# Page gathers of a hybrid decoder step: dynamic loads on SyncE replaced by indirect DMAs on GpSimd

## The chip, the cores and the metric

One core of one Trainium2 chip runs the whole program in one launch. The metric is the device time of the execution in microseconds; each number for the kernel before is a median of three runs.

## What is computed

One inference step of a two-layer hybrid decoder trunk in fp32, for a prompt of 1024 tokens and for 8 sequences of 4 new tokens ("sample") that have 512 past tokens each. Layer 0 combines retention with sparse attention, layer 1 combines multi-scale pooling with a state-space mixer, and each is followed by a SwiGLU feed-forward. Only layer 0 reads paged memory. Its sparse attention scores every key with a small indexer, takes the best 256 (prompt) or 129 (sample), and attends to those alone:

```python
def indexer_select(qi, wi, ki, qpos, topk):
    s = jax.nn.relu(jnp.einsum('bthd,bsd->bths', qi, ki))
    score = jnp.einsum('bths,bth->bts', s, wi)
    score = jnp.where(jnp.arange(L)[None, None, :] <= qpos[None, :, None], score, -jnp.inf)
    _, idx = lax.top_k(score, topk)

def attend_paged(q, k, v, qi, ki, wi, pool_k, pool_v, pool_ki, page_table, rel_bias):
    ki_past = pool_ki[page_table].reshape(db, n_past, IDX_DIM).astype(f32)
    idx, valid = indexer_select(qi, wi, jnp.concatenate([ki_past, ki], axis=1), qpos, topk)
    k_sel = gather_paged(pool_k, page_table, k, idx)
    v_sel = gather_paged(pool_v, page_table, v, idx)
```

For the samples the past keys, values and indexer keys lie in a pool of 40 pages of 128 tokens. `page_table` (8 x 4, int32) names the four pages of each sequence. So the kernel fetches 32 pages of `cache_kidx` (128 rows of 64 floats: 32 KB each), 32 of `cache_k` and 32 of `cache_v` (128 rows of 512 floats: 256 KB each), all at addresses known only on the chip.

## The kernel before

The kernel is written engine by engine. Each stage is a block with one instruction stream for SyncE (SP, which issues nearly all DMAs), GpSimd (POOL), TensorE (PE), ScalarE (ACT) and VectorE (DVE); semaphores tie the streams, each stream runs in its written order, and a barrier of all engines stands between stages. fp32 matmuls with weights are done as three passes over a rounded high part and a low remainder.

**stage_open** (about 0 to 530 us) normalizes x, projects it with the combined input matrix and scores the indexer. The projection has 63 units n: seven column blocks m of 512 by nine row tiles t (n = 9m + t), each of 24 matmuls (three passes over k = 0..7). The weights of block m are eight tiles of 128x512, numbered 8m + k. SP loads one into a ring of 4 raw slots (`load`, L279), ACT rounds it into `wh` (`high`, L534), POOL subtracts to make `wl` (`low`, L355), and PE uses both. ACT may round tiles k = 4..7 of the next block only when the last row tile of the present block frees their ring slots, so POOL's `low` comes in two bunches: four while the units go by, four just before the block begins. The prompt's scoring is spread over units 10 to 17 (24 pairs). At unit 18 (`PAIR_END`) SP waits for the page table, the scoring, a small DMA and `s_laid`, since the pages are put where the scored queries lay; then for sixteen units it reads two page numbers from SBUF into registers (`page_number`, L1469) and issues two page loads (L339), between its weight loads and output stores. PE turns the pages in units 36 to 43 (`turn_pages`, L408) and waits for all 32 before the first. DVE meanwhile finds each prompt row's 256th best score by a bit search.

**stage_attention_prompt** (about 654 to 750 us) attends for the prompt. In it SP reads the page table, the 32 page numbers, and loads the `cache_k` pages of sequences 0 to 5 into six slots (`HELD` = 6) of `g.pages`, four pages to a slot. POOL does nothing in it.

**stage_attention_sample** (about 751 to 807 us) attends for the samples. PE transposes the keys of sequence b (`turn(b)`, L1694), multiplies them with the queries (`known(b)`, L1701), and after the softmax multiplies the probabilities with the values of b = 0..7 (L1734). SP fetches the other ten groups of four pages, n = 6 to 15: `cache_k` of sequences 6 and 7, then `cache_v` of 0 to 7. Group n goes into the slot of group n - 6 and waits until PE has finished with that: groups 6 to 13 wait for `turn(n - 6)`, groups 14 and 15 for the value products of sequences 0 and 1. The waits, in SP's order:

```python
            for n in range(HELD, 2 * NB):
                before = n - HELD
                if before < NB:
                    sp.wait_ge(turned, H * (before + 1))
                else:
                    sp.wait_ge(made, before - NB + 1)
```

The output projection follows; it starts on POOL with eight plain DMAs (L1818) that reload x.

Of the kernel before, what the change touches and what calls it, by code (L numbers as in the profile page):

```python
# [23 lines left out]
P = 128  # L24
# [9 lines left out]
H = 4  # L34
# [34 lines left out]
def host_constants():  # L69
# [48 lines left out]
    put("head_idx", (head[:, None] == np.arange(IH)[None, :]) * 1.0)  # L118

# [36 lines left out]
def stage_open(g):  # L156
# [28 lines left out]
    table_in, cleared, pages_in = (g.sem(f"ix_{n}") for n in ("table", "cleared", "pages"))  # L185
# [12 lines left out]
    with ExitStack() as st:  # L198
# [10 lines left out]
        table = g.room(st, "ix_tab", [1, NB * NPAGE], I32)  # L209
# [20 lines left out]
        block = st.enter_context(nc.Block())  # L230

# [29 lines left out]
        def _(sp):  # L261
# [46 lines left out]
            with nc.allow_non_contiguous_dma("short rows"):  # L308
                sp.dma_start(table[:, :], g.ins["page_table"].rearrange("(o b) n -> o (b n)", o=1)).then_inc(table_in, 16)
# [17 lines left out]
            for n in range(TILES, UNITS):  # L327
                m, t = n // TILES, n % TILES
                if t < KD and m + 1 < EVEN_TM:
                    load((m + 1) * KD + t)  # L330
                store(n)
                if n == PAIR_END:
                    sp.wait_ge(table_in, 16)
                    sp.wait_ge(scored, len(PAIRS))
                    sp.wait_ge(odd_in, 16)
                    sp.wait_ge(s_laid, 1)
                if PAIR_END <= n < PAIR_END + NB * NPAGE // 2:
                    for p in range(2 * (n - PAIR_END), 2 * (n - PAIR_END) + 2):
                        sp.dma_start(pages[:, p, :], g.ins["cache_kidx"][0][bass.ds(page_number(g, sp, table, p), 1), :, :]  # L339
                                     .rearrange("n p d -> p (n d)")).then_inc(pages_in, 16)  # L340
                if n == TILES + 4:
                    sp.wait_ge(kw_copied, TILES)
                    sp.dma_start(g.outs["kidx_prompt"][0, 0].rearrange("(t p) d -> p t d", p=P), kw[:, 0:SMP, 0:ID]
                                 ).then_inc(kidx_stored, 16)
                    sp.dma_start(g.outs["kidx_sample"][0].rearrange("b t d -> (b t) d"), kw[0:NS, SMP, 0:ID]
                                 ).then_inc(kidx_stored, 16)
# [5 lines left out]
        def _(pool):  # L352
# [14 lines left out]
            for n in range(KD, EVEN_TM * KD):  # L367
                low(n)
            pool.wait_ge(gains_in, 48)
# [482 lines left out]
def build_program(nc, ins, outs, const_dram, place, kept):  # L852
    with ExitStack() as whole:
# [37 lines left out]
        with ExitStack() as even:  # L891
            with ExitStack() as att:
# [9 lines left out]
                with ExitStack() as kv:  # L902
                    g.qt = room(kv, "qt", [P, H, T])
                    g.kt = room(kv, "kt", [P, H, T])
                    g.va = room(kv, "va", [P, TILES, 512])
                    g.hank = room(kv, "hank", [P, H, 256])
                    stage_attention_prep(g)
                    g.pages = room(kv, "pages", [P, HELD, NPAGE, 512])
                    g.table = room(kv, "page_table", [1, NB * NPAGE], I32)
                    stage_attention_prompt(g)  # L910
                    stage_attention_sample(g)
# [555 lines left out]
def page_number(g, sp, table, n):  # L1467

    return sp.value_load(table[0:1, n:n + 1], min_val=0, max_val=g.ins["cache_k"][0].shape[0] - 1)  # L1469


def gather_pages(g, sp, name, b, arrived):

    slot = page_slot(name, b)
    for p in range(NPAGE):
        sp.dma_start(g.pages[:, slot, p, :],
                     g.ins[name][0][bass.ds(g.page_at[b * NPAGE + p], 1), :, :, :].rearrange("n p h d -> p (n h d)")
                     ).then_inc(arrived, 16)


def stage_attention_prompt(g):
# [7 lines left out]
    with ExitStack() as st:  # L1489
# [3 lines left out]
        stat = g.room(st, "at_stat", [P, 3, 4])  # L1493
        block = st.enter_context(nc.Block())
        near_ready, table_in = g.sem("at_near"), g.sem("at_table")
# [6 lines left out]
        @block.sync  # L1502
        def _(sp):
            with nc.allow_non_contiguous_dma("a small table"):
                sp.dma_start(g.table[:, :], g.ins["page_table"].rearrange("(o b) n -> o (b n)", o=1)).then_inc(table_in, 16)
            sp.wait_ge(table_in, 16)
            g.page_at = []
            for b in range(HELD):
                g.page_at += [page_number(g, sp, g.table, b * NPAGE + p) for p in range(NPAGE)]
                gather_pages(g, sp, "cache_k", b, g.k_in[b])  # L1510
            g.page_at += [page_number(g, sp, g.table, n) for n in range(HELD * NPAGE, NB * NPAGE)]
# [128 lines left out]
def stage_attention_sample(g):  # L1640
# [8 lines left out]
    with ExitStack() as st:  # L1649
# [1447 lines left out]
```

## Time and profile before

| | |
|---|---|
| median of 3 runs | 3091.32 us (3090.64 to 3092.32) |
| the profiled execution's own time | 3091.32 us |
| its span, first to last instruction | 3089.5 us |
| TensorE busy | 2830.0 us, 92% |
| VectorE / ScalarE / GpSimd busy | 43% / 23% / 6% |
| mean granted TensorE clock | 0.943 |
| `cache_k`, `cache_v` page loads (SP) | 32 + 32 of 256 KB, 3.3 and 4.7 us to landing |
| `cache_kidx` page loads (SP) | 32 of 32 KB, 1.7 us to landing |

The profile is one execution. Times in it count from the span's first instruction. The busy time of an engine leaves out waits and the issuing of DMAs on SP; POOL's own DMA instructions do appear as busy, since POOL computes their descriptors. "To landing" runs from the issue until the completion semaphore. A group's line number is that of the instruction in the source. A number in brackets after a row is the time that the engine stood idle before it, and what ended that.

### The profile page before, as it was taken

What the parts mean: (1) busy time and instruction counts of PE and PEld (TensorE: products, weight loads), DVE (VectorE), ACT (ScalarE), POOL (GpSimd) and SP (SyncE); (2) the same over time, 40 slices, a digit from 0 to 9 for tenths busy, and PEclk for the clock granted to TensorE, in tenths of its full rate; (3) what the DMA queues carried; (4) which work ended last, traced back from release to release, by engine and by line L of the source; (5) the groups of instructions that cost most, each with busy time, mean ns of one, the idle gap of its engine ahead of it and who ended that gap; (6) DMA issues with size and microseconds to landing.
All of it is one profiled execution on the core that took longest, in us unless ns stands there. A gap on an engine that the chain in (4) does not pass through costs nothing. (4 is left out here: it accounts for less than half of the span.)

```text
span 3089.5 us, 39325 instructions
## 1 busy us (share of the span) xinstructions
PE 2830.0 (92%) x16547; PEld 2596.1 (84%) x16547; DVE 1336.1 (43%) x2004; ACT 698.6 (23%) x1219; POOL 181.5 (6%) x144
## 2 busy tenths in 40 slices
PE   7999998669799999999999799677889999999998
PEld 6866766547689999999999799354889999999997
DVE  5269996364333332233323543475342333223324
ACT  3133231445212111111110322321321111111110
POOL 2101111000001000000000100060010000000000
PEclk9999999879899999999999899766889999999999
DMA  5212222461511112111110111101111112111111
GB/s 173 82 52 73 88 70 71 152 230 48 190 43 40 42 49 55 42 42 42 52 52 14 39 48 30 35 0 31 55 41 48 42 42 59 45 42 42 42 48 64
DMA packets 224266, 189.49 MB, mean 61 GB/s; under 512 B 24368, under 2 KB 174388, under 8 KB 224078
## 3 DMA queue, kind: packets, MB, share of 16 engines
q1 hardware_dynamic: 222565, 181.89, 19.9%
q0 software_dynamic: 1520, 4.97, 0.5%
q8 instruction: 140, 2.29, 0.3%
q14 instruction: 41, 0.33, 0.0%
HBM read 153.21 MB, written 33.50 MB: 60 GB/s over the span
## 5 line engine op out<-in xcount | busy, mean ns | idle before, releaser
L2211 DVE TENSOR_TENSOR xt<-ps,xt 128x1056 f32<-128x1056 f32 x176 | 221.1, 1256 | 205.1 <-PE ps L1995 205.1
L1995 PE MATMUL ps<-ffn_high,f_whG 128*128 128x352 f32 x1056 | 230.2, 326 | 12.7 <-DVE ffn_low L1925 7.8
L1995 PE MATMUL ps<-f_hidh,f_whD 128*128 128x352 f32 x1056 | 229.4, 325 | 9.9 <-DVE f_wlD L2190 9.9
L1995 PE MATMUL ps<-f_hidh,f_wlD 128*128 128x352 f32 x1056 | 229.2, 325 | 0.0
L1995 PE MATMUL ps<-ffn_low,f_whG 128*128 128x352 f32 x1056 | 229.1, 325 | 0.0
L1995 PE MATMUL ps<-ffn_low,f_whU 128*128 128x352 f32 x1056 | 228.7, 324 | 0.0
L1995 PE MATMUL ps<-f_hidl,f_whD 128*128 128x352 f32 x1056 | 228.3, 324 | 0.0
L1995 PE MATMUL ps<-ffn_high,f_whU 128*128 128x352 f32 x1056 | 227.8, 324 | 0.0
L1995 PE MATMUL ps<-ffn_high,f_wlG 128*128 128x352 f32 x1056 | 227.6, 324 | 0.0
L1995 PE MATMUL ps<-ffn_high,f_wlU 128*128 128x352 f32 x1056 | 226.6, 323 | 0.0
L495 PE MATMUL ps<-pe_wh,even_high 128*128 128x512 f32 (+1 forms) x504 | 205.9, 409 | 3.3 <-POOL pe_wl L355 3.0
L497 PE MATMUL ps<-pe_wh,even_low 128*128 128x512 f32 (+1 forms) x504 | 200.8, 398 | 0.0
L496 PE MATMUL ps<-pe_wl,even_high 128*128 128x512 f32 (+1 forms) x504 | 200.4, 398 | 0.0
L1995 PEld LDWEIGHTS ps<-ffn_high,f_whG 128*128 128x128 f32 x1056 | 180.4, 190 | 15.0 <-issue 12.8
L1995 PEld LDWEIGHTS ps<-f_hidh,f_whD 128*128 128x128 f32 x1056 | 181.2, 190 | 11.1 <-DVE f_wlD L2190 11.1
L1995 PEld LDWEIGHTS ps<-f_hidh,f_wlD 128*128 128x128 f32 x1056 | 182.1, 189 | 0.0
L1995 PEld LDWEIGHTS ps<-ffn_low,f_whG 128*128 128x128 f32 x1056 | 181.1, 189 | 0.0
L1995 PEld LDWEIGHTS ps<-ffn_high,f_wlG 128*128 128x128 f32 x1056 | 180.9, 189 | 0.0
L1995 PEld LDWEIGHTS ps<-f_hidl,f_whD 128*128 128x128 f32 x1056 | 180.5, 189 | 0.0
L1995 PEld LDWEIGHTS ps<-ffn_high,f_wlU 128*128 128x128 f32 x1056 | 180.5, 189 | 0.0
L1995 PEld LDWEIGHTS ps<-ffn_low,f_whU 128*128 128x128 f32 x1056 | 179.6, 187 | 0.0
L1995 PEld LDWEIGHTS ps<-ffn_high,f_whU 128*128 128x128 f32 x1056 | 179.4, 188 | 0.0
(499 smaller groups left out, 4304.8 us busy)
## 6 DMA issues: line engine op xcount, KB each, us to landing
pe_w<-in_w_in_even_dram SPq DMA_DIRECT2D x56, 256.0 KB, 2.8
proj<-pe_out SPq DMA_DIRECT2D x56, 256.0 KB, 2.0
ht_even<-in_w_gate_dram SPq DMA_DIRECT2D x22, 512.0 KB, 5.2
ht_even<-in_w_up_dram SPq DMA_DIRECT2D x22, 512.0 KB, 6.4
ht_even<-in_w_down_dram SPq DMA_DIRECT2D x22, 512.0 KB, 4.0
ht_odd<-in_w_gate_dram SPq DMA_DIRECT2D x22, 512.0 KB, 5.2
ht_odd<-in_w_up_dram SPq DMA_DIRECT2D x22, 512.0 KB, 6.4
ht_odd<-in_w_down_dram SPq DMA_DIRECT2D x22, 512.0 KB, 4.0
```

The lines of the kernel that those rows point to most:

```text
L495: pe.matmul(to, high, wh[:, at, :], start=(k == 0), stop=False)
L496: pe.matmul(to, high, wl[:, at, :], start=False, stop=False)
L497: last = pe.matmul(to, low, wh[:, at, :], start=False, stop=(k == KD - 1))
L1995: last = pe.matmul(g.ps[0:out_rows, b0 + c, 0:THIRD], lhs, rhs[:, c * THIRD:(c + 1) * THIRD], start=(first and n == 0), stop=(final and n ...
L2211: dve.tensor_tensor(xv, g.ps[:, 3 * (m % 2):3 * (m % 2) + 3, 0:THIRD], xv, ALU.add).then_inc(added, 1)
```

## The change

All 96 page loads move from SP, which used a page number in a register, to POOL as indirect DMAs: the row of each of the 128 partitions is read from an SBUF tile of row numbers, page * 128 + partition. The page table is loaded broadcast to all partitions, and one POOL operation makes the row numbers from it and a new constant column `page_row` (twice: in stage_open and in stage_attention_prompt). The register reads go. In stage_open POOL takes over SP's waits after its 24th `low` and issues sixteen indirect DMAs after `low(27)` and sixteen after `low(35)`. In the attention stages the groups of four pages keep their order and their waits, on POOL's queue.

```diff
+    put("page_row", i[:, None] * 1.0)
...
-        table = g.room(st, "ix_tab", [1, NB * NPAGE], I32)
+        table = g.room(st, "ix_tab", [P, NB * NPAGE], I32)
+        ids = g.room(st, "ix_ids", [P, NB * NPAGE], I32)
...
-                sp.dma_start(table[:, :], g.ins["page_table"].rearrange("(o b) n -> o (b n)", o=1)).then_inc(table_in, 16)
+                sp.dma_start(table[:, :], g.ins["page_table"].rearrange("b n -> (b n)").partition_broadcast(P)
+                             ).then_inc(table_in, 16)
...
-                if n == PAIR_END:
-                    sp.wait_ge(table_in, 16)
-                    sp.wait_ge(scored, len(PAIRS))
-                    sp.wait_ge(odd_in, 16)
-                    sp.wait_ge(s_laid, 1)
-                if PAIR_END <= n < PAIR_END + NB * NPAGE // 2:
-                    for p in range(2 * (n - PAIR_END), 2 * (n - PAIR_END) + 2):
-                        sp.dma_start(pages[:, p, :], g.ins["cache_kidx"][0][bass.ds(page_number(g, sp, table, p), 1), :, :]
-                                     .rearrange("n p d -> p (n d)")).then_inc(pages_in, 16)
...
             for n in range(KD):
                 low(n)
-            for n in range(KD, EVEN_TM * KD):
+            pool.wait_ge(gains_in, 48)
+            pool.wait_ge(table_in, 16)
+            pool.wait_ge(consts_in, 16)
+            pool.tensor_scalar(ids[:, :], table[:, :], float(PAGE), g.c("page_row"), ALU.mult, ALU.add
+                               ).then_inc(ids_ready, 1)
+            for n in range(KD, 3 * KD):
                 low(n)
-            pool.wait_ge(gains_in, 48)
+            pool.wait_ge(ids_ready, 1)
+            pool.wait_ge(scored, len(PAIRS))
+            pool.wait_ge(odd_in, 16)
+            pool.wait_ge(s_laid, 1)
+            for n in range(3 * KD, EVEN_TM * KD):
+                low(n)
+                if n in (3 * KD + 3, 4 * KD + 3):
+                    first = (n - 3 * KD) // KD * (NB * NPAGE // 2)
+                    for p in range(first, first + NB * NPAGE // 2):
+                        pool.indirect_dma_start(out=pages[:, p, :], out_offset=None, in_=key_rows,
+                                                in_offset=bass.IndirectOffsetOnAxis(ap=ids[:, p:p + 1], axis=0)
+                                                ).then_inc(pages_in, 16)
...
-def gather_pages(g, sp, name, b, arrived):
+def gather_pages(g, pool, name, b, arrived):
 
     slot = page_slot(name, b)
     for p in range(NPAGE):
-        sp.dma_start(g.pages[:, slot, p, :],
-                     g.ins[name][0][bass.ds(g.page_at[b * NPAGE + p], 1), :, :, :].rearrange("n p h d -> p (n h d)")
-                     ).then_inc(arrived, 16)
+        n = b * NPAGE + p
+        pool.indirect_dma_start(out=g.pages[:, slot, p, :], out_offset=None,
+                                in_=g.ins[name][0].rearrange("n p h d -> (n p) (h d)"),
+                                in_offset=bass.IndirectOffsetOnAxis(ap=g.ids[:, n:n + 1], axis=0)
+                                ).then_inc(arrived, 16)
...
+        @block.gpsimd
+        def _(pool):
+
+            pool.wait_ge(table_in, 16)
+            pool.tensor_scalar(g.ids[:, :], table[:, :], float(PAGE), g.c("page_row"), ALU.mult, ALU.add
+                               ).then_inc(ids_ready, 1)
+            pool.wait_ge(ids_ready, 1)
             for b in range(HELD):
-                g.page_at += [page_number(g, sp, g.table, b * NPAGE + p) for p in range(NPAGE)]
-                gather_pages(g, sp, "cache_k", b, g.k_in[b])
+                gather_pages(g, pool, "cache_k", b, g.k_in[b])
...
+        @block.gpsimd
+        def _(pool):
             for n in range(HELD, 2 * NB):
                 before = n - HELD
                 if before < NB:
-                    sp.wait_ge(turned, H * (before + 1))
+                    pool.wait_ge(turned, H * (before + 1))
                 else:
-                    sp.wait_ge(made, before - NB + 1)
+                    pool.wait_ge(made, before - NB + 1)
                 if n < NB:
-                    gather_pages(g, sp, "cache_k", n, k_in[n])
+                    gather_pages(g, pool, "cache_k", n, k_in[n])
                 else:
-                    gather_pages(g, sp, "cache_v", n - NB, v_in[n - NB])
+                    gather_pages(g, pool, "cache_v", n - NB, v_in[n - NB])
```

## Rows read from the trace of the kernel before

**Rows 1.** The page: busy time, share of the span and instructions of each engine.

```profile
PE 2830.0 (92%) x16547; PEld 2596.1 (84%) x16547; DVE 1336.1 (43%) x2004; ACT 698.6 (23%) x1219; POOL 181.5 (6%) x144
```

**Rows 2.** Busy time in 260 to 520 us: PE, PEld, DVE, ACT, POOL, clock, DMA.

```profile
260.00:520.00 260.00, 256.73 (x1105) 192.54 (x1104) 252.17 (x563) 79.34 (x259) 44.56 (x32) 1.00 0.24 75
```

**Rows 3.** The waits of 735 to 830 us: total us, times, longest.

```profile
POOL xt L1818 <- POOLq L932: 193.5, 1, 193.5
...
PE ps L1734 <- DMA pages<-in_cache_v_dram: 3.0, 1, 3.0
```

**Rows 4.** The timeline of the sample stage: start us, us, engine, line, operation.

```profile
753.52 11.16 SPq L1476 DMA_DIRECT2D pages<-in_cache_k_dram  x8
...
758.96 3.68 PE L1694 MATMUL ps<-cst,pages 128*128 128x128 f32 x16
...
764.09 1.97 PE L1694 MATMUL ps<-cst,pages 128*128 128x128 f32 x16
...
778.56 1.96 PE L1694 MATMUL ps<-cst,pages 128*128 128x128 f32 x16
...
785.16 3.47 DVE L1773 MEMSET as_kt<- 128x4096 f32 x1 [0.80 <-issue]
...
792.32 9.11 PE L1734 MATMUL ps<-pages,as_kt 128*32 128x128 f32 x224
...
804.45 1.79 PE L1734 MATMUL ps<-pages,as_kt 128*32 128x128 f32 x32 [3.02 <-DMA pages<-in_cache_v_dram]
```

**Rows 5.** SyncE's last two groups of page loads, timeline from 786 us.

```profile
794.31 3.97 SPq L1476 DMA_DIRECT2D pages<-in_cache_v_dram  x8
```

**Rows 6.** Line 1476, the page loads: duration ns min/median/max; time to landing.

```profile
L1476 SPq DMA_DIRECT2D pages<-in_cache_v_dram x32: 332/333/1188, 766.2 to 797.9; - x32
...
DMA to landing us min/median/max: 2.5/3.9/6.7
```

**Rows 7.** GpSimd's own operations by line: ns min/median/max; landing of L1818's DMAs.

```profile
L1818 POOL DMA_DIRECT2D xt<-xt_spill x8: 527/528/611, 809.4 to 813.1; - x8
...
DMA to landing us min/median/max: 6.3/10.4/14.8
...
L362 POOL DMA_DIRECT2D gain<-in_norm_mix_dram x1: 937/937/937, 2.0 to 2.0; - x1
...
L355 POOL TENSOR_TENSOR pe_wl<-pe_w,pe_wh x56: 1257/1297/2847, 14.3 to 482.5; 128x512 fp32r<-128x512 f32 x56
```

**Rows 8.** GpSimd's timeline around the two places of the index pages.

```profile
289.48 1.30 POOL L355 TENSOR_TENSOR pe_wl<-pe_w,pe_wh 128x512 fp32r<-128x512 f32 x1 [4.27 <-ACT pe_wh L534]
306.16 5.06 POOL L355 TENSOR_TENSOR pe_wl<-pe_w,pe_wh 128x512 fp32r<-128x512 f32 x4 [15.38 <-ACT pe_wh L534]
...
338.53 1.30 POOL L355 TENSOR_TENSOR pe_wl<-pe_w,pe_wh 128x512 fp32r<-128x512 f32 x1 [4.29 <-ACT pe_wh L534]
355.48 5.07 POOL L355 TENSOR_TENSOR pe_wl<-pe_w,pe_wh 128x512 fp32r<-128x512 f32 x4 [15.65 <-ACT pe_wh L534]
```

**Rows 9.** ScalarE evicts units 27 and 28 as soon as PE ends them.

```profile
315.10 0.60 ACT L579 ACTIVATE pe_out<-ps 128x512 f32<-128x512 f32 x1 [2.74 <-PE ps L497]
320.66 0.60 ACT L579 ACTIVATE pe_out<-ps 128x512 f32<-128x512 f32 x1 [4.96 <-PE ps L497]
```

**Rows 10.** PE's timeline: the first page transposes, in unit 36, and the next matmuls.

```profile
362.16 0.60 PE L408 MATMUL ps<-cst,ix_qt 128*64 128x128 f32 x4
362.51 0.48 PE L495 MATMUL ps<-pe_wh,even_high 128*128 128x512 f32 x1
```

**Rows 11.** VectorE beside GpSimd: timeline from 235 us, and line 1866 by duration.

```profile
244.58 2.10 DVE L775 SCALAR_TENSOR_TENSOR score<-ix_relu,ix_kw,score 128x1024 f32<-128x1024 f32 x1
...
257.27 2.65 DVE L775 SCALAR_TENSOR_TENSOR score<-ix_relu,ix_kw,score 128x1024 f32<-128x1024 f32 x2
...
L1866 DVE TENSOR_TENSOR ffn_low<-ht_even,ffn_high x8: 1250/1253/1258, 810.1 to 822.4; 128x1056 fp32r<-128x1056 f32 x8
```

**Rows 12.** The prompt stage, timeline: SyncE's 24 loads and two of VectorE's rows.

```profile
657.51 24.41 SPq L1476 DMA_DIRECT2D pages<-in_cache_k_dram  x24
...
668.62 0.35 DVE L1623 TENSOR_SCALAR at_logits<-at_logits,at_stat 128x256 f32<-128x256 f32 x1
...
670.53 0.35 DVE L1623 TENSOR_SCALAR at_logits<-at_logits,at_stat 128x256 f32<-128x256 f32 x1
```

More of the change, by code:

```diff
@@ L184, in stage_open @@
     chain = g.sem("ix_chain")
-    table_in, cleared, pages_in = (g.sem(f"ix_{n}") for n in ("table", "cleared", "pages"))
+    table_in, ids_ready, cleared, pages_in = (g.sem(f"ix_{n}") for n in ("table", "ids", "cleared", "pages"))
     pages_turned, pages_placed = g.sem("ix_turned"), g.sem("ix_placed")
@@ L230, in stage_open @@
         block = st.enter_context(nc.Block())
+        key_rows = g.ins["cache_kidx"][0].rearrange("n p d -> (n p) d")
         def width(m):
@@ L908, in build_program @@
                     g.pages = room(kv, "pages", [P, HELD, NPAGE, 512])
-                    g.table = room(kv, "page_table", [1, NB * NPAGE], I32)
+                    g.ids = room(kv, "page_rows", [P, NB * NPAGE], I32)
                     stage_attention_prompt(g)
@@ L1464, in page_slot @@
     return (b if name == "cache_k" else NB + b) % HELD
-def page_number(g, sp, table, n):
-    return sp.value_load(table[0:1, n:n + 1], min_val=0, max_val=g.ins["cache_k"][0].shape[0] - 1)
-def gather_pages(g, sp, name, b, arrived):
+def gather_pages(g, pool, name, b, arrived):
     slot = page_slot(name, b)
     for p in range(NPAGE):
-        sp.dma_start(g.pages[:, slot, p, :],
-                     g.ins[name][0][bass.ds(g.page_at[b * NPAGE + p], 1), :, :, :].rearrange("n p h d -> p (n h d)")
-                     ).then_inc(arrived, 16)
+        n = b * NPAGE + p
[3 more added lines that the diff above has]
+                                ).then_inc(arrived, 16)
 def stage_attention_prompt(g):
@@ L1493, in stage_attention_prompt @@
         stat = g.room(st, "at_stat", [P, 3, 4])
+        table = g.room(st, "at_tab", [P, NB * NPAGE], I32)
         block = st.enter_context(nc.Block())
-        near_ready, table_in = g.sem("at_near"), g.sem("at_table")
+        near_ready, table_in, ids_ready = g.sem("at_near"), g.sem("at_table"), g.sem("at_ids")
         g.k_in = g.slot_sems("at_k_in", NB)
@@ L1504, in _ @@
             with nc.allow_non_contiguous_dma("a small table"):
-                sp.dma_start(g.table[:, :], g.ins["page_table"].rearrange("(o b) n -> o (b n)", o=1)).then_inc(table_in, 16)
-            sp.wait_ge(table_in, 16)
-            g.page_at = []
+                sp.dma_start(table[:, :], g.ins["page_table"].rearrange("b n -> (b n)").partition_broadcast(P)
+                             ).then_inc(table_in, 16)
+        @block.gpsimd
[4 more added lines that the diff above has]
+            pool.wait_ge(ids_ready, 1)
             for b in range(HELD):
-                g.page_at += [page_number(g, sp, g.table, b * NPAGE + p) for p in range(NPAGE)]
-                gather_pages(g, sp, "cache_k", b, g.k_in[b])
-            g.page_at += [page_number(g, sp, g.table, n) for n in range(HELD * NPAGE, NB * NPAGE)]
+                gather_pages(g, pool, "cache_k", b, g.k_in[b])
         def spans(keys):
```

## The prediction

> **What bounds the kernel now.** I read the page first, then the busy time by stretches, then the waits and the timelines of the three stages that fetch pages. The page says that PE is busy 92% of the span [rows 1], so an edit to another engine's queue moves the time only where PE waits for it. In stage_open PE is busy 256.73 of 260 us with DVE beside it at 252.17 [rows 2]; nothing there waits for SP, which loads 32 index pages among its other work. In the prompt stage DVE, ACT and PE pass units to each other and no one waits for pages. Only in the sample stage does a page appear among the waits: PE stands 3.02 us before the last 32 value products, which start at 804.45 [rows 3, 4]. That wait is the one place where page loads set the end of a stage now. SP issued the last eight loads in 794.31 to 798.28 [rows 5], and 2 MB had to come in. Before that the pages are early, because SP needs 0.33 us for a load [rows 6] and so is always waiting for a slot, never behind. Keep that in view: the change replaces an issue of 0.33 us on an idle queue by a longer piece of work on POOL, and POOL is idle for 193.5 us before L1818 [rows 3].
>
> **The unknown: c, POOL's time for one indirect DMA.** The trace has none. The nearest rows are POOL's plain DMAs. One with 128 long rows takes 0.53 us; one of 1024 single floats 0.94 us [rows 7]. An indirect one has 128 rows, so 0.53 is the lower end; it must also read 128 row numbers from SBUF and work each into an address. The upper end adds the cost of a full POOL pass over 128x512 in SBUF, 1.30, to the dearer DMA: 0.94 + 1.30 = 2.24 us. I take 1.15: the dearer plain DMA plus some 0.2 for reading one column. It is nearer to the plain DMAs, since the column has one number in each partition and not 512.
>
> The second unknown is L, from the end of POOL's work on a DMA to its landing. SP's page loads land at the earliest 2.5 us after an issue of 0.33, so 2.2 at least [rows 6]. POOL's reload lands at the earliest 6.3 us after an issue of 0.53, so 5.8 at most, but that one is 528 KB and shares the engines with SP's weight loads [rows 7]. I take 2.6, near the row of the same size. The Trainium skill (DMA: Bandwidth & Descriptors, section Latency and other measured facts) puts the first byte of a GpSimd DMA at about 1 us and that of a SyncE one at about 0.6. By it L would be 2.2 + 0.4 = 2.6, an estimate that no row of this trace confirms.
>
> **Sample stage.** Ten groups of four gathers are queued on POOL in order. Group 7 is released when `turn(1)` ends, 758.96 + 3.68 = 762.64. The slot of group 8 comes free at 764.09 + 1.97 = 766.06, and `turn(7)` frees that of group 13 at 780.52 [rows 4]: five slots after the first in 14.46 us, one every 2.89 us. A group costs POOL 4c. With c above 0.72 POOL is slower than the slots, and groups 7 to 13 run back to back: they end at 762.64 + 28c. Group 14 is released by the first value products, and SP began it at 794.31 [rows 5]. If 28c is under 31.7 (c under 1.13), POOL waits there and ends group 15 at 794.31 + 8c; else it ends at 762.64 + 36c. With L the last page lands at 765.24 + 36c, against 804.45 now. Cost: 36c - 39.2. At c = 1.15 that is 41.4 - 39.2 = +2.2 us. At c = 1.0 it is 794.31 + 8 + 2.6 - 804.45 = +0.5. Below that, 2 MB still have to come in after 794.31, as before; the most there is to gain is the 3.0 us that PE waits [rows 3]. L at its ends adds -0.4 or +3.2. Keys are early enough: group 7 lands at 762.64 + 4c + 2.6 = 769.8 and `turn(7)` starts at 778.56 [rows 4].
>
> **stage_open.** What POOL now has to fit in: sixteen gathers after `low(27)`, which ends at 289.48 + 1.30 = 290.78, before `low(28)`, which started at 306.16; the four `low` end at 311.22 [rows 8]. What is queued behind them is `low(28)` to `low(31)`, and PE needs the last for the second of the last three matmuls of unit 27. That unit ends at 315.10, and a unit of 24 matmuls takes 5.56 us, so 0.23 each [rows 9]: needed at 314.6, slack 3.4. So the gathers are free if 16c is at most 306.16 + 3.4 - 290.78 = 18.8, c at most 1.17. The second sixteen follow `low(35)`, which ends at 339.83 [rows 8]. Two things wait for them: the page transposes at 362.16, with all pages landed [rows 10], so 16c is at most 362.16 - 2.6 - 339.83 = 19.7, c at most 1.23; and `low(36)` to `low(39)`, moved from 355.48, which have 4.4 us until PE wants the last at about 364.9, c at most 1.25. At c = 1.15 both bunches are hidden, the first with 0.4 us to spare: cost 0. Above the limits each bunch costs 16 us per us of c, straight on PE. POOL's new waits before `low(24)` are for things that were over by unit 18, where SP waited for them; `low(24)` comes later. The row number operation, the broadcast table and the extra constant column lie in the first 100 us, where POOL has no work between its eighth and ninth `low`: 0. A negative price is excluded, since PE has no wait for SP to lose.
>
> **What leaves SP.** 64 register reads and 96 issues of 0.33 us go [rows 6]. SP was waiting for evictions in between, and no engine waited for it: 0.
>
> **Prompt stage.** 24 gathers replace 24 issues that took 24.41 us [rows 12]. At c = 1.15 they take 27.6 us from about 657, over at 685; even 2.24 ends them at 711, and PE first wants a page at 751. Cost 0, unless they slow DVE (a rival, below).
>
> **Sum.** +2.2 + 0 + 0 + 0 on the profiled execution's own 3091.32 (span 3089.5 plus 1.8 around it), which is also the median of the runs: 3093.5 us.
>
> **The rivals.** One: issue-bound. If c is over 1.23, the chain of 36 gathers and both bunches bite together: cost (36c - 39.2) + 16(c - 1.17) + 16(c - 1.23), which passes 0.2% (6.2 us) at c = 1.23. At 1.5 it is 14.8 + 5.3 + 4.3 = 24.4, so 3115.7 us; at 1.7 it is 22.0 + 8.5 + 7.5 = 38.0, 3129; at the upper end 2.24, 41.4 + 17.1 + 16.2 = 74.7, 3166. For it speaks that each row number must be fetched and none of POOL's rows does that; against it that the dearest plain DMA, with eight times the rows, is 0.94 [rows 7]. This is the rival of the other side, and a strong one.
>
> Two: contention with DVE in the prompt stage. DVE's 128x1024 operation with two SBUF inputs took 2.10 us beside POOL's `low` and 1.33 without [rows 11], so POOL reading SBUF can hold DVE. From 657 to 685 DVE passes some 17 units, one of 0.35 us like L1623 each, about 1.8 us apart [rows 12]; if each waits for half a gather, 17 x 0.57 = 9.8 us and 3103.3. Against it: L1866 took 1250 to 1258 ns each time, under POOL's DMAs and after them [rows 11].
>
> Three: DVE holds POOL in the sample stage. If DVE's memset at 785.16 stops gathers that are then back to back, the chain of 36 moves by its 3.47 us [rows 4]: 3097.0. What speaks for it is the same pair of L775 rows; against it, that POOL's plain DMAs kept 527 to 611 ns beside L1866 [rows 7, 11]. The Trainium skill (SBUF — State Buffer, section SBUF: two separate sides) warns of this way: while VectorE works in a mode that takes both port pairs, GpSimd can't write descriptors, so its DMAs look stalled, and it advises to issue from SyncE. No memset row here stands beside a POOL DMA, so this trace leaves it open.
>
> Four: the last wait shrinks. If POOL is as quick as with plain rows (0.53), the last pages are at most 3.0 us earlier: 3088.3, still within 0.2%. To be faster by more, something off this list would have to give, such as a better granted clock.
>
> Five: nothing shows. Pages arrive by the same DMA engines in the same order, c is 0.9 to 1.1, and the last page lands where it did: 3091.
>
> **How the numbers follow.** 0.2% is 6.2 us, about what a measurement of this kernel can tell from no change. Chances: c between 1.1 and 1.23, my forecast, 0.25; nothing shows, 0.23; the memset holds POOL, 0.04; the last wait shrinks, 0.04; issue-bound, 0.32; DVE held, 0.08; faster by more than 0.2%, 0.04. Within 0.2%: 0.25 + 0.23 + 0.04 + 0.04 = 0.56. Slower: 0.40. The forecast's own range is 3090 to 3098. The range for 8 in 10 has to reach into the issue-bound case, to c = 1.7: 3088 to 3129.
>
> **What would show it.** Right: POOL's indirect DMAs at about 1.15 us each; in stage_open PE without a wait for L355 at units 27 and 36; in the sample stage POOL busy from 762.6 to about 804 with no gap, PE's wait before the last 32 products about 5 us, and SP idle. Wrong: gathers over 1.23 us, then waits of PE for `pe_wl` and for the last two or three value groups, each longer than the one before; or DVE rows in 657 to 685 that are longer than those of the kernel before. The thing that would break the forecast is c alone: 0.1 us more than taken is 3.6 us in the sample stage and up to 3 us in stage_open.

## The result, and the profile after

| | before | after |
|---|---|---|
| median | 3090.98 us (3085.18 to 3092.32) | 3145.78 us (3140.76 to 3152.85) |
| ratio | 1 | 1.0186, 95% interval 1.0172 to 1.0200 |
| profiled execution: own time, span | 3091.32, 3089.5 us | 3153.78, 3151.9 us |

The changed kernel is 1.9% slower, some 55 us by the medians and 62.4 us between the two profiled spans, since the profiled execution lies 8 us above the median of its kernel. The forecast of 3093.5 us missed, and so did its range up to 3129. The page after has PE busy for 14 us more than [rows 1] with the same 16547 matmuls, at a mean granted clock of 0.933 against 0.943; the rest of the difference is idle time.

```profile
PE 2844.3 (90%) x16547; PEld 2598.4 (82%) x16547; DVE 1332.9 (42%) x2004; ACT 698.1 (22%) x1219; POOL 270.0 (9%) x242
```

The first thing to read is c, the unknown of the forecast. The view that groups instructions by line, POOL alone, tiles' shapes apart (busy us, mean ns of one | idle before, and its releasers):

```profile
L378 POOL DMA_INDIRECT ix_qt<-in_cache_kidx_dram,ix_ids x32 | 30.5, 952 | 9.4 <-issue 9.3
L1483 POOL DMA_INDIRECT pages<-in_cache_k_dram,page_rows x32 | 30.4, 950 | 102.4 <-PE ps L1711 93.3 <-issue 8.8 <-POOL page_rows L1521 0.3
L1483 POOL DMA_INDIRECT pages<-in_cache_v_dram,page_rows x32 | 30.3, 947 | 24.3 <-PE ps L1751 10.2 <-issue 8.5 <-PE ps L1711 3.6
```

An indirect DMA keeps POOL for 0.95 us, and 0.30 us of "issue", the profile's word for a wait in which it sees no cause, stand before the next one: a gather starts every 1.25 us. An index page and a page of keys, 32 KB against 256 KB, cost the same. So c, as the forecast used it, is 1.25 and not 1.15. The forecast's own formula makes of that (36 x 1.25 - 39.2) + 16 x (1.25 - 1.17) + 16 x (1.25 - 1.23): 5.8 + 1.3 + 0.3 = 7.4 us, or 3099. It is an eighth of what was lost, and none of it shows in the trace as the forecast had it: PE has no wait for `pe_wl` after 290 us in stage_open, and none for a page in the sample stage.

Where the rest is comes out by cutting both traces at the same instructions: PE's last matmul of stage_open, its first of the prompt stage, the first key transpose of the sample stage, and the transpose of that stage's output.

| stretch | before | after | difference |
|---|---|---|---|
| start to the last matmul of stage_open | 529.3 | 548.7 | +19.4 |
| to the first matmul of the prompt stage | 124.4 | 123.5 | -0.9 |
| prompt stage, to the first key transpose | 97.5 | 120.0 | +22.5 |
| sample stage, to the transpose of its output | 55.4 | 77.7 | +22.3 |

That is 63.3 us; the rest of the kernel keeps its length. Not all of the first row belongs to the gathers: `low(27)`, the last operation before the first of them, starts at 293.45, where it started at 289.48 before [rows 8], so 4.0 us were lost ahead of any gather. From there to the last matmul of stage_open it is 255.3 us against 239.8, or +15.5. The start of `low(27)` lies between 287.9 and 293.6 us in the kernels of this document, so whether the 4.0 us come from the change is not shown. The attention stages lost more, also the one with the longest cover, the prompt stage, where no gather is waited for at all.

The waits of 672 to 715 us, the time in which POOL issues the prompt stage's 24 gathers, name what stands still (total us, times, longest; the same rows of before have no wait on "remote"):

```profile
ACT at_probs_t L1589 <- remote: 23.5, 3, 10.4
DVE ht_even L1643 <- remote: 21.8, 3, 13.0
PE ps L1563 <- ACT at_probs_t L1589: 18.0, 2, 9.6
PEld ps L1563 <- issue: 14.6, 6, 10.0
```

"Remote" is the profile's word for a release for which it finds no event on another engine. By the code ACT's copy at L1589 waits for PE's transposes (L1552) and for earlier value products, and DVE's at L1643 for PE's value products (L1563). The timeline of the same stretch, put together from PE, ACT, DVE and POOL:

```profile
675.61 1.01 POOL L1483 DMA_INDIRECT pages<-in_cache_k_dram,page_rows  x1 [0.27 <-POOL page_rows L1521]
...
687.70 0.27 ACT L1589 COPY at_probs_t<-ps 128x128 f32<-128x128 f32 x1 [3.28 <-remote]
688.11 0.46 PE L1563 MATMUL ps<-at_probs_t,va 128*128 128x128 f32 x2 [3.11 <-issue]
688.41 0.38 PE L1552 MATMUL ps<-cst,at_logits 128*128 128x128 f32 x2
...
694.72 0.29 DVE L1643 COPY ht_even<-ps 128x128 f32<-128x128 f32 x1 [7.42 <-remote]
698.32 0.37 ACT L1589 COPY at_probs_t<-ps 128x256 f32<-128x256 f32 x1 [9.85 <-remote]
698.83 1.19 PE L1563 MATMUL ps<-at_probs_t,va 128*128 128x128 f32 x4 [9.61 <-ACT at_probs_t L1589]
...
704.49 0.95 POOL L1483 DMA_INDIRECT pages<-in_cache_k_dram,page_rows  x1 [0.30 <-issue]
709.49 0.29 DVE L1643 COPY ht_even<-ps 128x128 f32<-128x128 f32 x1 [13.03 <-remote]
709.59 0.37 ACT L1589 COPY at_probs_t<-ps 128x256 f32<-128x256 f32 x1 [10.40 <-remote]
```

PE's two transposes end at 688.79 by the trace, and the copy that waits for them starts at 698.32, 9.5 us later; the products end at 688.57, and DVE's copy starts at 694.72. Then PE itself stands 9.6 us, for ACT. The first gather started at 675.61, the last at 704.49. The first 9 us of the run do no harm, then two rounds of some 10 us pass, and after 709.6 all is in step again. I call this the late releases: with gathers one after another, what PE has done reaches ACT and DVE late. PE itself also stands once, 3.11 us, for "issue".

stage_open shows both forms more clearly. ACT's timeline, to be held against [rows 9], PE's in unit 26, and POOL's, against [rows 8]:

```profile
317.85 1.57 ACT L586 ACTIVATE pe_out<-ps,pe_tables 128x128 f32<-128x128 f32 x4 [13.90 <-remote]
...
326.18 0.60 ACT L590 ACTIVATE pe_out<-ps 128x512 f32<-128x512 f32 x1 [1.97 <-PE ps L508]
```

```profile
307.50 0.40 PE L508 MATMUL ps<-pe_wh,even_low 128*128 128x512 f32 x1
307.74 0.39 PE L506 MATMUL ps<-pe_wh,even_high 128*32 128x512 f32 x1
...
311.36 0.40 PE L508 MATMUL ps<-pe_wh,even_low 128*32 128x512 f32 x1 [0.23 <-issue]
312.77 0.39 PE L506 MATMUL ps<-pe_wh,even_high 128*32 128x512 f32 x1 [1.02 <-issue]
315.56 0.59 PE L507 MATMUL ps<-pe_wl,even_high 128*32 128x512 f32 x1 [2.40 <-issue]
316.26 0.58 PE L508 MATMUL ps<-pe_wh,even_low 128*32 128x512 f32 x1
317.66 0.63 PE L506 MATMUL ps<-pe_wh,even_high 128*32 128x512 f32 x1 [0.82 <-issue]
...
320.22 0.59 PE L506 MATMUL ps<-pe_wh,even_high 128*128 128x512 f32 x1
```

```profile
293.45 1.29 POOL L350 TENSOR_TENSOR pe_wl<-pe_w,pe_wh 128x512 fp32r<-128x512 f32 x1 [4.25 <-ACT pe_wh L545]
294.90 1.07 POOL L378 DMA_INDIRECT ix_qt<-in_cache_kidx_dram,ix_ids  x1 [0.16 <-issue]
...
313.82 0.95 POOL L378 DMA_INDIRECT ix_qt<-in_cache_kidx_dram,ix_ids  x1 [0.30 <-issue]
320.01 5.06 POOL L350 TENSOR_TENSOR pe_wl<-pe_w,pe_wh 128x512 fp32r<-128x512 f32 x4 [5.23 <-ACT pe_wh L545]
```

The last matmul of unit 25 starts at 307.50, and ACT can evict that unit only at 317.85, some 10 us late, while PE has long been at work on unit 26. That speaks for a late signal rather than a late matmul. But then PE stands too, for 4.5 us in four gaps within unit 26, and the code has no wait between the matmuls of that unit. After it had stood, its matmuls start every 0.43 us in place of 0.23; the granted clock over the unit is 0.74, where it was 1.00 before. Unit 26 takes 12.5 us in place of 5.55, and unit 35, beside the second bunch, 13.9. The two make 15.3 us, so they are the whole loss of 15.5.

`low(28)` starts at 320.01, 26.6 us after `low(27)`, where it was 16.7 before. Its gathers were over at 314.77, and it waited 5.23 us more for ACT, which had stood 13.90 us; but PE did not wait for it. Unit 27 is evicted at 326.18 in place of 315.10, which is +11.1 us, 7.1 of them for the first bunch and 4.0 from before it.

So two things are seen: late releases of PE's work in all three stages, and PE standing where the code has no wait, here and in the sample stage. Whether they are one thing, the traces can't tell.

### The profile page after: what moved, and what is told of

Same layout as the page of the kernel before. It is cut to its first block and busy times, and to the rows that moved or that the text cites. A ratio compares the mean times of both kernels' runs of the same rounds, so it can differ in the third digit from the quotient of the medians.

```text
span 3151.9 us, 38951 instructions
## 1 busy us (share of the span) xinstructions
PE 2844.3 (90%) x16547; PEld 2598.4 (82%) x16547; DVE 1332.9 (42%) x2004; ACT 698.1 (22%) x1219; POOL 270.0 (9%) x242
## 5 line engine op out<-in xcount | busy, mean ns | idle before, releaser
L2012 PEld LDWEIGHTS ps<-ffn_high,f_whG 128*128 128x128 f32 x1056 | 180.4, 190 | 15.5 <-issue 13.3
L2012 PEld LDWEIGHTS ps<-f_hidh,f_whD 128*128 128x128 f32 x1056 | 181.1, 190 | 11.1 <-DVE f_wlD L2207 11.1
## 6 DMA issues: line engine op xcount, KB each, us to landing
pe_w<-in_w_in_even_dram SPq DMA_DIRECT2D x56, 256.0 KB, 2.8
proj<-pe_out SPq DMA_DIRECT2D x56, 256.0 KB, 2.0
```

What stands on the lines that cost most here:

```text
L2012: last = pe.matmul(g.ps[0:out_rows, b0 + c, 0:THIRD], lhs, rhs[:, c * THIRD:(c + 1) * THIRD], start=(first and n == 0), stop=(final and n ...
```

## The experiments

Twelve kernels, in the order of the questions. The prompt stage is the cleanest place for them, since no one waits for its gathers: its length is a direct reading of what they do to others. Where it has no dense gathers it takes 97.5 to 98.1 us in every kernel; the sample stage left as changed scatters more, from 73.6 to 81.0.

**Which stages pay.** The attention stages changed, the index pages left on SP as before:

```
+                if PAIR_END <= n < PAIR_END + NB * NPAGE // 2:
+                    for p in range(2 * (n - PAIR_END), 2 * (n - PAIR_END) + 2):
+                        sp.dma_start(pages[:, p, :], g.ins["cache_kidx"][0][bass.ds(page_number(...), 1), :, :] ...)
...
-                    for p in range(first, first + NB * NPAGE // 2):
-                        pool.indirect_dma_start(out=pages[:, p, :], ...)
```

> The index pages are loaded by SyncE as in the kernel before; the attention stages are those of the changed kernel. Theory H (held signals: while GpSimd issues indirect DMAs back to back, TensorE's semaphore increments reach the other engines 6 to 14 us late, and each stage pays for it): the prompt and the sample stage lose 22.6 and 22.2 us as in the changed kernel and the first stage loses nothing, so 3091 + 45 = 3134 to 3138 us. Theory G (GpSimd's time per gather alone, 1.25 us, counts): the prompt stage loses nothing and the sample stage 36 x 1.25 - 39.2 = 6 us, so 3097 us.

3130.28 us, ratio 1.0143 (1.0125 to 1.0160). stage_open ends at 527.3, where it ended at 529.3 before; the prompt stage takes 119.3 us and the sample stage 81.0. So the losses of the attention stages are no later effect of stage_open.

**Is it POOL as the issuer, or the indirect DMA?** Every gather replaced by a plain DMA of the same size from POOL, at a fixed page, so that the content of the page table is left out:

```
-        pool.indirect_dma_start(out=g.pages[:, slot, p, :], out_offset=None, ...)
+        pool.dma_start(g.pages[:, slot, p, :], g.ins[name][0, n, :, :, :].rearrange("p h d -> p (h d)") ...)
```

> All 96 gathers become plain DMAs on GpSimd's queue at fixed pages (the page table's content is left out, so the pages are not the table's). Bytes, rows, buffers, waits and places are unchanged. Theory H in its wide form (any DMA from GpSimd holds the signals): the losses remain wherever the DMAs run back to back, though each run is shorter at about 0.55 us a DMA: 24 x 0.55 = 13 us instead of 30 in the prompt stage, so some 3105 to 3115 us. Theory H in its narrow form (it is the indirect DMA): no late signals at all, 3088 to 3093 us. Theory G: 3088 to 3093 us too, since 0.55 us is under the 1.1 us at which the chain of 36 begins to matter.

3088.5 us, ratio 1.0013 (1.0001 to 1.0025): 0.13%, or nearly nothing. The stages are at 97.5 and 56.0 us. The same queue, the same places in it, the same bytes; the 24 of the prompt stage in one row of POOL's timeline, 0.53 us apart and twice as dense as the gathers:

```profile
657.45 12.75 POOL L1481 DMA_DIRECT2D pages<-in_cache_k_dram  x24 [0.30 <-POOL page_rows L1517]
```

**Is it the density?** Each prompt-stage gather waits for one more unit of DVE:

```
     for p in range(NPAGE):
         n = b * NPAGE + p
+        if pace:
+            pace(p)                 # pool.wait_ge(scaled, 4 * b + p + 4)
```

> In the prompt stage each of the 24 gathers waits for one more finished unit, so that they come 1.6 to 4 us apart and not 1.25. Theory H with a backlog that only a back-to-back run builds up: the prompt stage returns to about 97 us from 120, 3146 - 22 = 3124 us. If each gather costs the engines a fixed time (22.6 / 24 = 0.94 us), the spacing changes nothing: 3146 us. Theory G: the prompt stage was never touched by it, no change.

3128.78 us, ratio 1.0140 (1.0123 to 1.0158). The prompt stage is back at 97.8 us with all its 24 gathers, which still take 0.94 us each but start 1.4 to 2.0 us apart in their first part and 2.6 us in the mean:

```profile
679.68 1.00 POOL L1485 DMA_INDIRECT pages<-in_cache_k_dram,page_rows  x1 [9.70 <-DVE at_logits L1639]
681.06 0.94 POOL L1485 DMA_INDIRECT pages<-in_cache_k_dram,page_rows  x1 [0.37 <-DVE at_logits L1639]
682.71 0.95 POOL L1485 DMA_INDIRECT pages<-in_cache_k_dram,page_rows  x1 [0.70 <-DVE at_logits L1639]
```

**Is it the bytes or the rows?** Two kernels with prompt-stage gathers that fetch less, the rest of each page left out: 64 bytes of each row, and 32 of the 128 rows.

```
+    pool.indirect_dma_start(out=g.pages[:, b, p, 0:16], ... "n p h (c d) -> (n p h c) d", d=16)     # narrow
+    pool.indirect_dma_start(out=g.pages[0:32, b, p, :], ... ap=g.ids[0:32, b * NPAGE + p:b * NPAGE + p + 1] ...)   # rows32
```

> The prompt stage's 24 gathers fetch 64 B of each row instead of 2048 (the rest of the keys of sequences 0 to 5 stays unset, the row addresses are others). Same number of instructions, rows and completions, 1/32 of the bytes. Theory H by the work of issuing: the stage still loses about 22 us, 3146 us. Theory B (the traffic of the transfers on GpSimd's queue holds the signals): the stage returns to 97 us, 3124 us.

> In the prompt stage each of the 24 gathers fetches the rows of 32 partitions instead of 128 (the rest of the keys of sequences 0 to 5 stays unset). If the hold goes with the rows that GpSimd looks up, the stage falls from 120 us to about 100 and the time per gather falls clearly below 0.95 us; if it goes with the instructions, both stay: 115 to 120 us and 0.9 us.

Narrow rows: 3148.69 us, ratio 1.0202 (1.0185 to 1.0219), prompt stage 120.1. Fewer rows, one execution: 3152.61 us, prompt stage 120.2. Neither helps. The windows of both stages (us, then busy us of PE, PEld, DVE, ACT, POOL, the clock, DMA share, GB/s), the narrow one first, show DMA all but idle and the stage as long as ever:

```profile
669.40:789.50 120.10, 92.33 (x537) 71.03 (x537) 68.54 (x227) 51.27 (x115) 23.08 (x25) 0.87 0.02 3
```

```profile
668.40:788.60 120.20, 93.58 (x537) 71.77 (x537) 68.32 (x227) 51.21 (x115) 21.13 (x25) 0.83 0.05 14
```

A gather of 32 rows took POOL 0.87 us against 0.95 with 128, so most of the price does not go with the rows.

**Is it a long run of any DMA?** 72 plain DMAs of POOL one behind the other in the prompt stage, 64 bytes a row, three for each page and the rest of the page left out:

```
+            for r in range(3):
+                for n in range(HELD * NPAGE):
+                    pool.dma_start(g.pages[:, n // NPAGE, n % NPAGE, 16 * r:16 * r + 16], ...)
+            pool.wait_ge(again, 16 * 2 * HELD * NPAGE)
```

> In the prompt stage 72 plain DMAs on GpSimd's queue in one run (64 B from each of 128 rows, fixed pages, so the keys of sequences 0 to 5 are mostly unset), about 39 us of uninterrupted issuing, longer than the 30 us of the 24 gathers. Theory H narrow (the indirect DMA does it): the stage takes 97 to 99 us. Theory L (any run of GpSimd DMAs of more than some 10 us holds the signals, and the plain ones had only run for 13 us): the stage loses 20 us or more.

One execution, 3121.01 us. The prompt stage takes 98.0 us, while POOL issues for 38.6 us, longer than the 30 of the gathers:

```profile
668.34 38.32 POOL L1527 DMA_DIRECT2D pages<-in_cache_k_dram  x72 [0.30 <-POOL page_rows L1521]
```

So neither POOL busy for long nor many plain DMAs in a row do it.

**How long a run is free?** The gathers of the prompt stage in three runs of eight:

```
+                if b % 2 == 0:
+                    pool.wait_ge(scaled, (4, 14, 23)[b // 2])
```

> In the prompt stage the 24 gathers go out in three runs of eight (10 us each), after 4, 14 and 23 finished units. Theory H: the first late signals came 10 to 13 us into a run, so runs of eight lose 0 to 2 us each and the stage takes 97 to 104 us against 120. A theory in which the loss goes with the gathers issued, spaced or not in runs: 115 to 120 us.

One execution, 3131.7 us, the prompt stage 109.0: half of the loss is left, which is neither the 97 to 104 us of the theory nor the 115 to 120 of the other. The first run began at 681.97 and its eighth gather at 690.88. ACT's timeline has a late release at its end, 9.3 us after the start of the run:

```profile
691.29 0.37 ACT L1591 COPY at_probs_t<-ps 128x256 f32<-128x256 f32 x1 [2.57 <-remote]
```

Eight in a row are thus too many; the runs cost (109.0 - 97.5) / 3 = 3.8 us each.

**Distance, or the wait that makes it?** In the paced kernel POOL also stopped for DVE. Here it never stops, but does memsets into memory that nothing reads:

```
+            for c in range(0, 160, 32):
+                pool.memset(fill[:, n, c:c + 32], 0.0)      # spaced; 16 columns, ten of them: spaced_more
```

> The kernel after; in the prompt stage POOL has behind each of its 24 gathers five memsets of 128x32 (a few tenths of a us to 0.6 us together) into memory that nothing reads, and no wait. A gather then starts every 1.7 to 2.0 us, as in the kernel in which each waited for a unit, but POOL is busy all the time and stops for nothing. Theory (indirect DMAs that follow each other every 1.25 us hold TensorE's signals; what cures it is the distance between them): the prompt stage is back at 97 to 99 us and the kernel some 22 us under the kernel after, 3124 to 3130. Rival one (POOL's wait on another engine's signal was the cure, not the distance): 118 to 122 us and 3146 to 3152. Rival two (what counts is how long POOL is busy without a stop): a run of 40 to 45 us in place of 30, and the stage at 125 us or more.

> The kernel with memsets behind the prompt stage's gathers, with ten of 128x16 in place of five of 128x32. In that kernel a gather started every 1.50 us and the stage took 104.7 us, where it is 120 at 1.25 us and 97.5 without gathers; the memsets took 0.08 us each. Ten narrower ones should take some 0.7 us, a gather every 1.75 to 1.9 us. Theory (the distance between gathers is what counts): the stage at 97 to 99.5 us and the kernel 5 to 7 us under that one, 3130 to 3133. Rival (the memsets give back a part by something else, such as a pause of 0.16 us behind them, and the rest needs POOL to wait on another engine): the stage stays at 104 to 106.

Both one execution. With five memsets 3137.45 us and the stage 104.7: between what the theory and its rival had expected, so both missed. But the memsets were quicker than thought, and a gather started every 1.50 us, not 1.7 to 2.0. With ten it was every 1.69 us, and 3128.61 us with the stage at 98.1, as expected. POOL's timeline of the first and of the second kernel:

```profile
678.81 0.96 POOL L1483 DMA_INDIRECT pages<-in_cache_k_dram,page_rows  x1 [0.16 <-issue]
679.75 0.39 POOL L1489 MEMSET at_fill<- 128x32 f32 x5
680.30 0.96 POOL L1483 DMA_INDIRECT pages<-in_cache_k_dram,page_rows  x1 [0.16 <-issue]
```

```profile
674.96 0.97 POOL L1483 DMA_INDIRECT pages<-in_cache_k_dram,page_rows  x1 [0.16 <-issue]
675.91 0.56 POOL L1489 MEMSET at_fill<- 128x16 f32 x10
676.64 0.96 POOL L1483 DMA_INDIRECT pages<-in_cache_k_dram,page_rows  x1 [0.16 <-issue]
```

The series in the prompt stage, from one start to the next:

| 24 DMAs of POOL | distance, us | stage, us |
|---|---|---|
| indirect, back to back | 1.25 | 120.0 |
| indirect, five memsets | 1.50 | 104.7 |
| indirect, ten memsets | 1.69 | 98.1 |
| indirect, each after a unit | 1.4 at the least, 2.6 in the mean | 97.8 |
| plain, back to back | 0.53 | 97.5 |
| none (before) | - | 97.5 |

More distance gives the time back whether POOL waits or works in between. The rows with memsets are one execution each, and 98.1 us can't be told from 97.5.

**The same in stage_open.** The kernel with the paced prompt stage, and the index gathers split among the `low`:

```
+            some = {24: 3, 25: 3, 26: 3, 27: 4, 31: 5, 32: 3, 33: 3, 34: 3, 35: 5}
...
-                if n in (3 * KD + 3, 4 * KD + 3):
+                if n in some:
```

> On top of the spacing in the prompt stage, the first stage's 32 gathers are split into runs of three to five after nine of GpSimd's subtractions (24 to 27, 31 to 35), 5.6 us apart and more. The sample stage stays as changed. Theory H (a signal of TensorE is held only once a back-to-back run of indirect DMAs has gone on for some 8 us): the first stage ends near 529 us as before, 19 us earlier than in the changed kernel, and with the prompt stage's 22 the kernel comes to about 3091 + 22 = 3108 to 3114 us. Theory F (a fixed loss for each gather, in the first stage 0.6 us each): 3128 us as with the prompt stage alone.

3111.71 us, ratio 1.0081 (1.0062 to 1.0099). stage_open ends at 531.4 in place of 548.7 (in the kernels that leave its gathers as changed it ended between 541 and 549), and the prompt stage takes 97.5; what is left is the sample stage, 76.7 us. From `low(27)` to its end stage_open takes 239.6 us, against 239.8 before and 252.8 to 256.0 in the kernels with its gathers in two bunches: nothing of its loss is left. The first thirteen gathers stand in 276.69 to 296.97 us, in runs of three and four at 1.25 to 1.4 with a `low` between the runs, 1.69 us apart in the mean. So a pause after a few gathers does as well here as an even distance did in the prompt stage.

**The sample stage.** To that kernel, two of each group's four pages from SP, by plain loads with page numbers in registers, the other two gathered by POOL:

```
     slot = page_slot(name, b)
-    for p in range(NPAGE):
+    for p in pages:                 # (0, 2) for POOL; SP loads 1 and 3
```

> The kernel with both stages paced, and in the sample stage two of the four pages of each group from POOL by gathers and the other two from SP by loads with page numbers in registers. POOL then needs 2.5 us for its part of a group, and slots come free every 2.9 us until the slot of group 13, so its gathers are 1.45 us apart on the mean. Theory (the 36 gathers back to back hold the signals of the key transposes and of the value products, and the chain of 36 x 1.25 us ends late): the chain of POOL is 18 gathers and ends with the slots, the signals come in time; the sample stage takes 55 to 62 us in place of 76.7, the kernel 3092 to 3098. Rival (in this stage it is not the density of the gathers but where the last one lands, or the gathers beside SP's loads are late anyway): 65 us or more, 3100 and up.

3089.5 us, ratio 1.0012 (1.0003 to 1.0022). The sample stage takes 54.4 us, a us less than before. POOL's timeline shows why: mostly pairs at 1.25 us with a pause behind each, and twice four in a row. The harm is small: PE stands five times for 0.3 us during and just after the last four gathers.

```profile
765.13 0.95 POOL L1491 DMA_INDIRECT pages<-in_cache_v_dram,page_rows  x1 [0.85 <-PE ps L1745]
766.39 0.95 POOL L1491 DMA_INDIRECT pages<-in_cache_v_dram,page_rows  x1 [0.30 <-issue]
768.22 0.95 POOL L1491 DMA_INDIRECT pages<-in_cache_v_dram,page_rows  x1 [0.89 <-PE ps L1745]
```

In this version 76 of the 96 pages come by POOL's gathers, and the time is that of before within 0.2%.

**The change without its indirect DMAs.** The kernel after, with plain DMAs whose page numbers POOL reads into registers:

```
+    return pool.value_load(table[0:1, n:n + 1], min_val=0, max_val=...)
...
+        pool.dma_start(g.pages[:, slot, p, :], g.ins[name][0][bass.ds(g.page_at[n], 1), :, :, :] ...)
```

> The kernel after, with every gather as a plain DMA of POOL whose page number POOL reads from the table into a register: the same queue and the same places in it, the reference's work in full. Theory (the cost is that of the indirect DMA, not of POOL as the issuer): as with fixed pages, 3089 to 3094, the stages at 97.5 and 56 us, and POOL's time for a DMA 0.54 us with some tenths for the register. Rival (issuing from POOL among the low parts costs by itself once page numbers must be read): the second bunch of sixteen in stage_open grows by the reads, and the kernel is at 3098 or more.

3090.22 us, ratio 1.0012 (1.0002 to 1.0022), stages 97.6 and 53.9 us. In stage_open these DMAs start every 1.15 us, as dense as the gathers, and nothing is late (in the prompt stage they come in fours with a pause between):

```profile
298.57 0.53 POOL L378 DMA_DIRECT2D ix_qt<-in_cache_kidx_dram  x1 [0.62 <-issue]
299.71 0.54 POOL L378 DMA_DIRECT2D ix_qt<-in_cache_kidx_dram  x1 [0.61 <-issue]
```

No version was faster than the kernel before. What in the chip makes the releases late and PE stand is not shown. The experiments rule out the bytes, the number of rows down to 32, POOL's busy time and the number of plain DMAs. They leave the indirect DMA as the cause, and how densely these follow each other as what sets the cost.

## Why the prediction was wrong, point by point

- **c, POOL's time for a gather.** Taken as 1.15, measured 1.25 from start to start: 0.95 of work, nearer to the guess of the dearer plain DMA [rows 7] than thought, and 0.30 of "issue" between, a term that the forecast did not have. By its own formulas it costs 7.4 us in place of 2.2. A small miss, inside the bounds of 0.53 and 2.24. The version with registers shows for stage_open that the formulas were not the trouble: its DMAs there start every 1.15 us, the c of the forecast. `low(28)` comes 3.6 us late against a slack of 3.4, PE waits 0.3 us for `pe_wl`, and from `low(27)` to its end the stage takes 240.2 us against 239.8.
- **stage_open, cost 0: failed.** The step asked only when POOL would be free for `low(28)` and `low(36)`. That part held nearly: both started after a wait for ACT, of 5.23 and 4.43 us, and PE waited for neither. But PE stood within units 26 and 35 for no wait of the code, and the stage lost 15.5 us from `low(27)` on. Spread out, the same 32 gathers lost nothing.
- **Prompt stage, cost 0: failed**, and this is the step to learn from. "Over at 685 or 711, and PE first wants a page at 751" is true, and the stage still lost 22.5 us. The forecast looked for harm only through what waits for the gathers, and through VectorE's memory accesses. The gathers harmed engines that have nothing to do with them, by late releases: PE stood 18.0 us for ACT and 3.1 us for "issue".
- **Sample stage, +2.2: mis-sized tenfold**, 22.3 measured. Of it 17.5 us are lost before a value page matters: the value products start 41.1 us into the stage before (792.32 in [rows 4], less 751.2) and 58.6 after. The value products then take 19.1 us in place of 14.3, which is 4.8. That it lies near the 5.8 that the chain of POOL makes at c = 1.25 is chance: the products wait for no page, where they waited 3.0 us before [rows 3], so the term 36c - 39.2 was not at work. PE's busy time in the stage grew by 9.1 us (51.1 against 42.0) at a granted clock of 0.71 against 0.83, and its idle time by the rest. POOL was not busy from the start to the end as expected: its waits for PE grew, because the slots came free late. PE's timeline of the last products, against the 9.11 us that 224 of them took in one row of [rows 4]:

```profile
850.77 6.10 PE L1751 MATMUL ps<-pages,as_kt 128*32 128x128 f32 x102
857.32 0.42 PE L1751 MATMUL ps<-pages,as_kt 128*32 128x128 f32 x4 [0.45 <-issue]
858.73 0.43 PE L1751 MATMUL ps<-pages,as_kt 128*32 128x128 f32 x5 [0.99 <-issue]
860.16 1.13 PE L1751 MATMUL ps<-pages,as_kt 128*32 128x128 f32 x5 [1.00 <-issue]
861.64 1.12 PE L1751 MATMUL ps<-pages,as_kt 128*32 128x128 f32 x4 [0.35 <-issue]
863.75 5.75 PE L1751 MATMUL ps<-pages,as_kt 128*32 128x128 f32 x136 [0.99 <-issue]
```

  PE gets four or five matmuls done between gaps while the last eight gathers are issued, 853.01 to 862.73, and runs freely 1 us after them. The gaps come after 102, 106, 111, 116 and 120 products, all within the 32 of the fourth sequence, where the code has no wait. The first comes 4.3 us after the first of these eight gathers, sooner than in the prompt stage.
- **What leaves SP, 0: right.** With plain DMAs in the same new places the kernel kept its time.
- **Rival one, issue-bound,** had the sign and the threshold right, c over 1.23, and the size wrong: 7.4 us at the measured c, where 55 to 62 were lost. Its marks were absent too: no wait of PE for `pe_wl` beside the gathers and none for a value page.
- **Rival two, DVE held in the prompt stage,** named the right stage by the wrong way. DVE's operations kept their durations (L1637, which is L1623 before: 286, 521 and 754 ns at the least, in the median and at the most, against 286, 520 and 755); its waits grew. The Trainium skill (SBUF — State Buffer, section SBUF: two separate sides) tells of VectorE holding up GpSimd's descriptors; here the harm went the other way, from GpSimd's DMAs to the work of TensorE, ScalarE and VectorE.
- **Rival three, the memset,** was not at work: it ran from 843.61 to 847.08, and POOL issued nothing between 842.81 and 853.01.
- **The range** ended at 3129 because every case in it was a sum of POOL's time, and none let a DMA cost an engine that did not wait for it. So the step that failed is the 0 of the prompt stage and of stage_open, and with the same cause the +2.2 of the sample stage; the runs showed 22.5, 15.5 and 22.3 us in their place.

## What to carry to other kernels

Cost an instruction that the trace does not have in two ways: what it takes on its own engine, and what a run of it does to engines that never wait for it; for the second a probe of one stage, where nothing waits for the result, is worth more than any sum. In this kernel indirect DMAs one behind another cost time in all three stages, both where a unit of work is some 3 us long and where it is 5.5. So don't issue them in long runs beside TensorE's work: start them 1.7 us apart, which one execution in one stage shows, or keep to runs of two to five with pauses. Where the address is one number for a whole page, a plain DMA with that number in a register does the same and harms nothing.

## What the runs showed of the hardware

- An indirect DMA from POOL takes 0.95 us with 128 rows, whether a row is 64 bytes or 2 KB (947 to 952 ns), and 0.87 us with 32 rows; 0.30 us lie before the next. A plain one takes 0.54 us, and 24 back to back take 0.53 us each.
- Beside indirect DMAs back to back TensorE's results reach ScalarE and VectorE late, by 9.5 us where both ends stand in the trace, in the prompt stage from about 9 us after the start of a run. 24 of them cost 22.5 us there at a distance of 1.25 us, 7.2 at 1.50 and 0.6, which is within the scatter, at 1.69.
- TensorE also stands in steps of up to 2.4 us where the code has no wait: 4.5 us in all within unit 26, and from 4.3 us after the start of the last run of eight.
- Plain DMAs of POOL with a register read before each, at 1.15 us, and 72 of them at 0.53 us do none of this.
- A register read on POOL costs some 0.6 us: plain DMAs with a read between them start every 1.15 us where back to back they start every 0.53.
